# Attention output factors: broadcast by matmuls into PSUM in place of a round trip through DRAM

**Profile.** The page is one execution under the profiler, slowest core; times in us unless marked ns, Lnnn a source line. Parts: engine busy times, 40 slices in busy tenths (PEclk is TensorE's granted clock), DMA queues, the critical chain, the costliest instruction groups (busy, mean ns, idle before and its releaser), DMA issues.

```text
span 1400.6 us, 22064 instructions
## 1 busy us (share of the span) xinstructions
PE 1239.2 (88%) x7898; PEld 725.4 (52%) x7898; DVE 719.1 (51%) x1728; ACT 412.7 (29%) x931; POOL 233.3 (17%) x335
## 2 busy tenths in 40 slices
PE   4999999999989869988959999899998993999980
PEld 3455556767756534433435554676666662444330
DVE  0344436777834625553514453567786445455442
ACT  2111145766611201111111111567665110111101
POOL 1220021110121112211111001211111111111212
PEclk9899999999999979999969999999999996999995
DMA  9800188010052887999950005760113344899955
GB/s 346 303 15 1 62 302 240 17 47 17 16 177 80 318 358 262 351 375 358 312 174 14 1 1 180 271 153 16 48 31 97 130 153 167 325 372 367 336 179 181
DMA packets 75625, 250.48 MB, mean 179 GB/s; under 512 B 6551, under 2 KB 15392, under 8 KB 62896
## 3 DMA queue, kind: packets, MB, share of 16 engines
q1 hardware_dynamic: 56080, 183.26, 35.1%
q0 software_dynamic: 18976, 63.94, 15.9%
q10 hardware_dynamic: 432, 1.36, 0.2%
HBM read 219.12 MB, written 31.08 MB: 179 GB/s over the span
## 4 chain that ended last, share of the span: by engine, by line
PE 63%; DMA 20%; DVE 7%; issue 6%; DVEq 1%; ACT 1%; POOL 1%; SPq 0%; POOLq 0%; ACTq 0%
PE ps L1907 17%; DMA x_rows<-arena,idx 13%; PE ps L2098 10%; PE ps L1799 8%; PE ps L1981 8%; PE ps L2254 5%; PE ps L2034 5%; PE ps L1824 2%; PE ps L2296 2%; PE ps L2248 2%; DVE ring L1362 2%; DMA ring<-in_w_mod 2%; DMA ring<-in_w_in 1%; DMA x<-in_x_sample 1%; DMA hT_region<-h_rows,idx 1%
## 5 line engine op out<-in xcount | busy, mean ns | idle before, releaser
L1907 PE MATMUL ps<-ring,hT_region 128*128 128x512 f32 (+1 forms) x640 | 270.3, 578 | 3.4 <-ACT hT_region L990 3.4
L1907 PEld LDWEIGHTS ps<-ring,hT_region 128*128 128x128 f32 x640 | 120.9, 192 | 134.4 <-issue 133.9
L1362 DVE TENSOR_SCALAR_CACHE_REDUCE ring<-ps 128x768 f32<-128x768 f32 (+1 forms) x168 | 132.7, 820 | 95.5 <-PE ps L1981 77.6
L1044 ACT ACTIVATE ring<-ring,negm 128x768 f32<-128x768 f32 (+1 forms) x168 | 137.6, 820 | 26.8 <-DVE ring L1362 26.8
L2098 PE MATMUL ps<-ring,hT_region 128*128 128x384 f32 (+1 forms) x480 | 143.5, 454 | 0.0
L2254 PE MATMUL ps<-ring,hT_region 128*128 x272 | 127.2, 623 | 10.3 <-SPq L600 4.3
L1981 PE MATMUL ps<-arena,qT 64*128 64x384 f32 (+1 forms) x640 | 124.8, 507 | 8.5 <-DVE ring L1362 4.1
L2098 PEld LDWEIGHTS ps<-ring,hT_region 128*128 128x128 f32 x480 | 89.2, 190 | 42.9 <-issue 1.5
L2034 PE MATMUL ps<-work,arena 128*64 128x128 f32 x1600 | 105.0, 278 | 5.6 <-ACT work L1060 4.3
L1060 ACT ACTIVATE work<-ps 128x512 f32<-128x512 f32 x128 | 75.8, 592 | 89.1 <-PE ps L1799 89.1
L2034 PEld LDWEIGHTS ps<-work,arena 128*64 128x64 f32 x1600 | 85.9, 136 | 24.6 <-issue 14.3
(11 more groups left out here) (305 smaller groups left out, 1724.3 us busy)
## 6 DMA issues: line engine op xcount, KB each, us to landing
ring<-in_w_mod SPq DMA_DIRECT2D x24, 2048.0 KB, 10.5
ring<-in_moe_w_gate SPq DMA_DIRECT2D x32, 1024.0 KB, 11.6
ring<-in_moe_w_up SPq DMA_DIRECT2D x32, 1024.0 KB, 15.2
arena<-in_moe_w_down SPq DMA_DIRECT2D x32, 1024.0 KB, 14.3
ring<-in_w_in SPq DMA_DIRECT2D x6, 2048.0 KB, 20.2
arena<-mod_rows POOLq DMA_DIRECT2D x12, 512.0 KB, 5.7
arena<-fac_rows POOLq DMA_DIRECT2D x20, 256.0 KB, 4.4
x_rows<-x POOLq DMA_DIRECT2D x10, 512.0 KB, 3.1
```

The costliest lines, as they stand in the source:

```text
L1044: act.activation(v, v, ACT.Exp, bias=negm[:, 2 * (k % 3) + m:2 * (k % 3) + m + 1], scale=-1.0, accum_out=sums[:, c:c + 1]).then_inc(exp_do ...
L1362: ts(o_, i_, -pair_of(p)[4], None, ALU.mult, ALU.min, accum_out=col).then_inc(m_ready, 1)
L1907: last = mm(ps[:, b, 0:n], hT[:, c, t * P:(t + 1) * P], w[:, c, :], start=(c == 0), stop=(c == KC - 1))
```

**Old kernel.**

| | us |
|---|---|
| median of 3 runs | 1402.45 |
| lowest, highest | 1402.38, 1412.82 |
| the profiled execution, its own time | 1402.38 |
| its span in the profile | 1400.6 |
| PE busy (share of the span) | 1239.2 (88%) |
| DVE busy | 719.1 (51%) |
| ACT busy | 412.7 (29%) |
| POOL busy | 233.3 (17%) |
| PE busy from 248 to 402 us (layer 0, tiles 1 to 4 of attention) | 144.56 of 154.00 |
| DVE busy in the same stretch | 111.72 |
| PE busy from 402 to 460 us (layer 0, output projection) | 58.00 of 58.00 |

**Reference program.**

```python
def one(qblk):
    s = jnp.einsum('bqhgd,bkhd->bhgqk', qblk, k).astype(jnp.float32) * scale
    p = jax.nn.softmax(s, axis=-1)
    return jnp.einsum('bhgqk,bkhe->bqhge', p.astype(v.dtype), v)
...
o_d = rms_norm(o1.astype(jnp.float32) - lam * o2.astype(jnp.float32), diff_g) * (1.0 - lam_init)
...
o = jnp.concatenate([o_a, o_g, o_d], axis=-1)
return jnp.einsum('bse,ed->bsd', o, w_out)
```

**Patch.** The factors no longer leave the chip's core. TensorE multiplies each column of `fac`, repeated 64 times, with the identity, so that PSUM holds every factor already spread over the 64 partitions of its head: 16 matmuls that fill banks 4 and 5. VectorE multiplies `oT` straight from PSUM, in three products instead of two. The products of tile t-2 stand at pair 0 of tile t (before: the copy at pair 0, the products at pair 5); those of tile 3 come after the last step of attention, those of tile 4 after block (1, 1) of the output projection. The rest of the diff gives new names to semaphores (`p_fac`, `f_ss`, `f_rs`).

```diff
                 def factors(t):
...
-                def factors_out(t):
-                    pool.wait_ge(fT_copied, l * NT + t + 1)
-                    dma(fac_rows[l, t], facT).then_inc(s_fout, 16)
-
-                def factors_in(t):
-                    pool.wait_ge(s_fout, 16 * (l * NT + t + 1))
-                    if t >= 1:
-                        pool.wait_ge(oT_ready, l * NT + t)
-                    by_half = fac_rows[l, t].rearrange("(c m) n -> m c n", m=2)
-                    for m in range(2):
-                        dma(factors_of(t)[64 * m:64 * (m + 1)],
-                            by_half[m].unsqueeze(0).to_broadcast([64, KC, P])).then_inc(s_fin, 16)
...
-                def factors_copy(t):
-                    dve.wait_ge(r_done, l * NT + t + 1)
-                    cp(facT, ps[0:16, 4, 0:P]).then_inc(fT_copied, 1)
-
                 def normalise(t):
 
-                    dve.wait_ge(s_fin, 32 * (l * NT + t + 1))
-                    f = factors_of(t)
-                    o_ = oT[:, 0:6, t * P:(t + 1) * P]
-                    tt(o_, o_, f[:, 0:6, :], ALU.mult)
+                    dve.wait_ge(r_done, l * 2 * NT + 2 * t + 1)
+                    o_ = oT[:, 0:4, t * P:(t + 1) * P]
+                    tt(o_, o_, ps[:, 4, :].rearrange("p (c n) -> p c n", c=4), ALU.mult)
+                    dve.wait_ge(r_done, l * 2 * NT + 2 * t + 2)
+                    o_ = oT[:, 4:6, t * P:(t + 1) * P]
+                    tt(o_, o_, ps[:, 5, 0:256].rearrange("p (c n) -> p c n", c=2), ALU.mult)
                     o_ = oT[:, 6:8, t * P:(t + 1) * P]
-                    stt(o_, o_, df_col[:], f[:, 6:8, :], ALU.mult, ALU.mult).then_inc(oT_ready, 1)
+                    stt(o_, o_, df_col[:], ps[:, 5, 256:512].rearrange("p (c n) -> p c n", c=2),
+                        ALU.mult, ALU.mult).then_inc(oT_ready, 1)
...
                     if p == 0 and t >= 2:
-                        factors_copy(t - 2)
-                    if p == 5 and t >= 2:
                         normalise(t - 2)
...
-                    if t == 1:
-                        normalise(NT - 2)
                     x_add(t, 1)
                     if t == 1:
-                        factors_copy(NT - 1)
-                    if t == 3:
                         normalise(NT - 1)
...
                         if p == 9 and b == 0:
-                            pe.wait_ge(fT_copied, l * NT + t)
+                            pe.wait_ge(oT_ready, l * NT + t)
...
                 def factors_T(t):
 
                     pe.wait_ge(fac_ready, l * NT + t + 1)
-                    tr(ps[0:16, 4, 0:P], fac).then_inc(r_done, 1)
+                    for r in range(2):
+                        for q in range(4):
+                            u = 4 * r + q
+                            for m in range(2):
+                                last = mm(ps[64 * m:64 * (m + 1), 4 + r, q * P:(q + 1) * P],
+                                          fac[:, 2 * u + m:2 * u + m + 1].to_broadcast([P, 64]), ident[:],
+                                          start=True, stop=True)
+                        last.then_inc(r_done, 1)
...
                     if p == 0 and t >= 2:
                         pe.wait_ge(pt_evac[0], units_before(l, t - 1, 7, 0))
+                        pe.wait_ge(pt_evac[1], units_before(l, t - 1, 7, 1))
                         factors_T(t - 2)
```

More of the change, by code:

```diff
@@ L169, in trunk @@
     h_rows = scratch("h_rows", (P + NT * P, D))
-    fac_rows = scratch("fac_rows", (DEPTH, NT, 16, P))
     x_rows = [scratch(f"x_rows{l}", (P + NT * P, D)) for l in range(DEPTH)]
@@ L264, in trunk @@
         dctx = ckvT[:]
[L265 to L269, removed]
         sq = modrow[:, 768:1024]
@@ L411, in trunk @@
         ms_used = sem("ms_used")
+        p_fac = sem("p_fac")
         fac_ready = sem("fac_ready")
-        fT_copied = sem("fT_copied")
-        s_fout = sem("s_fout")
-        s_fin = sem("s_fin")
         r_done = sem("r_done")
@@ L455, in trunk @@
         eps_in = sem("eps_in")
+        f_ss = sem("f_ss")
+        f_rs = sem("f_rs")
         f_out = sem("f_out")
@@ L779, in factors @@
                 def factors(t):
+                    n = 2 * (l * NT + t)
                     pool.wait_ge(ms_used, l * NT + t + 1)
[L782 to L787, removed]
-                    pool.tensor_tensor(fac[:, 12:16], msv[:], rec1[:], ALU.mult).then_inc(fac_ready, 1)
-                def factors_out(t):
-                    pool.wait_ge(fT_copied, l * NT + t + 1)
-                    dma(fac_rows[l, t], facT).then_inc(s_fout, 16)
-                def factors_in(t):
-                    pool.wait_ge(s_fout, 16 * (l * NT + t + 1))
-                    if t >= 1:
-                        pool.wait_ge(oT_ready, l * NT + t)
-                    by_half = fac_rows[l, t].rearrange("(c m) n -> m c n", m=2)
-                    for m in range(2):
-                        dma(factors_of(t)[64 * m:64 * (m + 1)],
-                            by_half[m].unsqueeze(0).to_broadcast([64, KC, P])).then_inc(s_fin, 16)
+                    pool.tensor_tensor(msv[:], msv[:], rec1[:], ALU.mult).then_inc(p_fac, 1)
+                    pool.wait_ge(p_fac, n + 1)
+                    rsqrt(msv[:], msv[:], 4).then_inc(p_fac, 1)
+                    pool.wait_ge(p_fac, n + 2)
+                    pool.tensor_tensor(fac[:, 12:16], msv[:], rec1[:], ALU.mult).then_inc(fac_ready, 1)
                 for j in range(MOD_FIRST, N_MOD):
@@ L820, in _ @@
                         dma(gain_b, row_b(a["norm2_g"][l], D)).then_inc(s_a2, 16)
-                    if t >= 1:
-                        factors_out(t - 1)
-                        factors_in(t - 1)
                     squares(t)
@@ L831, in _ @@
                 rows(b2b, 3, s_bcast)
-                factors_out(NT - 2)
-                factors_in(NT - 2)
                 squares(NT - 1)
@@ L855, in _ @@
                     x_store(t)
-                    if t == 1:
-                        factors_out(NT - 1)
-                    if t == 2:
-                        factors_in(NT - 1)
                 x_store(NT - 1)
@@ L917, in _ @@
             for t in range(NT):
-                pool.wait_ge(ss1_ready, DEPTH * NT + t + 1)
-                rsqrt(rsf[:, t:t + 1], ssf[:, t:t + 1], 1).then_inc(rs1_ready, 1)
+                pool.wait_ge(f_ss, t + 1)
+                rsqrt(rsf[:, t:t + 1], ssf[:, t:t + 1], 1).then_inc(f_rs, 1)
             pool.wait_ge(s_once, 144)
@@ L978, in final_sums @@
                 act.activation(work[:, 1024 * (t % 2):1024 * (t % 2 + 1)], x_t[t], ACT.Square, scale=D ** -0.5,
-                               accum_out=ssf[:, t:t + 1]).then_inc(ss1_ready, 1)
+                               accum_out=ssf[:, t:t + 1]).then_inc(f_ss, 1)
                 act.drain()
@@ L1199, in final_scale @@
                 dve.wait_ge(s_once, 144)
-                dve.wait_ge(rs1_ready, DEPTH * NT + t + 1)
+                dve.wait_ge(f_rs, t + 1)
                 stt(x_t[t], x_t[t], rsf[:, t:t + 1], gain_f, ALU.mult, ALU.mult).then_inc(f_out, 1)
@@ L1405, in mean_squares @@
                     if t >= 1:
-                        dve.wait_ge(r_done, l * NT + t)
+                        dve.wait_ge(r_done, l * 2 * NT + 2 * t)
                     dve.reciprocal(fac[:, 0:12], s_[:, 0:12])
```

**Effect.** The kernel now needs 1.1% more time.

The kernel after the change takes 1419.57 us (median of 7 runs, 1415.65 to 1424.67), the kernel before 1402.45 us (7 runs). The ratio is 1.0109, with a 95% interval from 1.0082 to 1.0138: slower by 1.1%, or 12 to 19 us. In a second set the same two kernels took 1415.72 and 1403.93 us (6 and 11 runs), ratio 1.0085, [1.0066, 1.0104]. The first profiled execution after took 1415.01 us, its span is 1413.3 us (before: 1400.6).

The account below looks back on a forecast made before the run. The prediction took TensorE as the bound inside a tile and VectorE's chain of waits at the turns between query tiles. Its terms, 9.6 + 1.7 - 1.0 = +10.3 on 1402.45, gave about 1412.5 us, range 1405 to 1417.

Parts of the forecast that it names:

- The direction: Whole kernel: slower, 1402.45 to about 1412.5 us; chances 0.03 faster by over 1%, 0.79 within 1%, 0.18 slower by over 1%.
- The turns are VectorE's: three products for one copy, about 1.2 us at each of eight, +9.6.: Turns between query tiles, both layers: VectorE's three PSUM products replace a 0.27 us copy, about 1.2 us more each, +9.6 us.
- TensorE's matmuls hide behind VectorE at the turns.: Four turns of each layer: TensorE's 16 matmuls, about 1.0 us, replacing a 0.28 us transpose, hide behind VectorE.
- 16 matmuls are 16/24 of 1.53 us, 1.0 us; for the last tile +0.9 a layer.: Last tile, in the TensorE-bound output projection: the matmuls show, about +0.9 us a layer, +1.7 us in all.
- The round trip through DRAM is off the path but for one wait of layer 0, -1.0.: Factors' write and broadcast read go; only in layer 0 did they delay GpSimd's squares, idling TensorE 0.99 us: -1.0 us.
- All else stays.: Stages the change doesn't touch: no term in the sum, which put +10.3 us on the whole kernel's 1402.45.

**Why the prediction was wrong.**

The prediction forecast 1412.5 us, from 1405 to 1417; measured were 1419.57 us, and 1415.72 in the second set. The direction was right.

The main cause of the loss, with its number: the change puts a broadcast on TensorE and three products on VectorE at the turns between query tiles. At three of the four turns of each layer both engines lie on the path that sets the end, at the fourth VectorE alone. The eight turns cost 8.5 us, the broadcast of the last tile in the TensorE-bound output projection 3.6 us, and 1.1 us comes back from a wait: 11.0 us in all, the same to 0.01 us in two traces of the kernel after, out of 12 to 17 us measured.

- *The turns are VectorE's: three products for one copy, about 1.2 us at each of eight, +9.6.* The size held roughly, 1.05 to 1.13 at seven of them and 0.98 at one. The products took 1.40 us from the first start to the last end and stand where the copy of 0.27 us stood.
- *TensorE's matmuls hide behind VectorE at the turns.* This step failed. With the matmuls alone added to the kernel before, and nothing for VectorE, the inner turns already grew by 1.13 to 1.34 us, and VectorE stood idle for 1.33 us waiting for the scores. With the products alone they grew by 1.04 to 1.25, with both by 1.18 to 1.39. Each is enough, and the costs overlap. With the change in place and each of its matmuls issued twice, the inner turns grew by another 1.4 to 1.8 us for 1.8 us of added matmuls. Only at the fourth turn of a layer did the step nearly hold: there the matmuls alone added 0.39 us and the products alone 1.16. The trace before had shown it. These are the scores of the turn, which end at 306.67, where the copy ends at 306.70:

```profile
305.11 1.56 PE L1981 MATMUL ps<-arena,qT 64*128 64x384 f32 x8 [0.49 <-DVE ring L1362]
```

TensorE had 0.49 us of idle time ahead of these scores and no more. The change puts 1.92 us of matmuls in the place of 0.28 us of transposition, which by this estimate from the rows leaves some 1.15 us over; in the trace after, the scores start 1.03 us later than the row maxima allow. The error did not show in the sum, since two costs that overlap pay as one; it would show at once for whoever tried to win the time back on VectorE alone.

- *16 matmuls are 16/24 of 1.53 us, 1.0 us; for the last tile +0.9 a layer.* This term of the sum was mis-sized by two. The row "x24" holds 12 matmuls of fp32, each in two rows, so 16 matmuls are 32 rows and took 1.92 to 1.97 us. The last tile cost 1.78 us a layer, 3.6 in all and not 1.7. The subtraction was loose too: 1.0 less the 0.28 of the transposition is 0.7 and not 0.9. The size is also why the matmuls did not hide: 1.0 us from 304.34 on would have ended 0.25 us after the scores' old start at 305.11. The Trainium skill ("FP8 and Floating Point Precision", TensorE Precision Notes) has fp32 pass the array four times. The output projection agrees: 8 matmuls of 384 columns took 5.16 us in the chain of waits, where an estimate from four passes, with one column in each cycle of 2.4 GHz, gives 5.12. The broadcast does not: the same estimate gives 3.41 us for its 16 matmuls of 128 columns, whose weights are 64 columns wide, and they took 1.92 to 1.97. The measurement decides there.
- *The round trip through DRAM is off the path but for one wait of layer 0, -1.0.* The size held, 1.10 us. But the wait was not the round trip's for certain: with the matmuls alone or the products alone added, and the round trip kept, it closed as well. There GpSimd waited 5.98 and 5.43 us for its write of the factors to land, and 7.40 us in the trace before. That this term came out is in part luck.
- *All else stays.* The sum set 10.3 us on the whole kernel and had no term for stages that the change doesn't touch. For the stages that it touches 10.3 against 11.0 is close, by two errors that nearly cancel: 1.1 too much at the turns, 1.9 too little at the last tile. Between the layers TensorE's idle time was 5.6 to 5.8 us longer, and the stage took 4.2 to 4.5 us more in both traces. When TensorE's program was moved by some 198 instructions, with the change in place, the idle time was 6.63 us, as before the change (6.80), and the stage 178.15 us (before 177.5). The kernel's time stayed where it was (1416.41 us), so this term alone is not shown to be what took the time beyond the range.

What stays open: the rest between the stages' sum and the runs, and with it why the first set lies beyond the range and the second within it. In the first trace after, whose own time of 1415.01 us lies within the range, the span grew by 12.7 us: 11.0 in the two stretches, 4.5 between the layers, and -2.8 elsewhere. Of the last, the end of the kernel, from the last indirect store on, was 2.7 us shorter, and 2.5 us shorter in the second trace after. With the program moved it was not (31.3 us, before 30.4), so it may depend on the program's place as well, the other way round; that is not shown. Other stages change from trace to trace, also with stretches of half clock (1.2 GHz): one stage ahead of the change took 61.43 us at full clock in the trace before and in the second after, and 63.06 us with 3.4 us of half clock in the first after. The median of the first set, 1419.57, lies 3.9 us above that of the second, for one and the same kernel, and no run here says why.

**What to carry to other kernels.**

When two engines reach a meeting point within a few tenths of a microsecond of each other, both are on the path: work moved from a third engine onto either lengthens it, and what is saved on one alone comes back as idle time on it. Before an fp32 matmul is priced from a row of the profile, count how many rows the source's matmuls make there; here an fp32 transposition made one and an fp32 matmul two. Relief for an engine or a queue that nothing waits for (here 8 us of GpSimd's time in each stretch) is worth only the waits that end on it, and such a wait may close by itself once another part of the schedule moves.

**What the runs showed of the hardware.**

TensorE's idle time at the start of the second layer depends on where its program stands: 6.80 and 6.82 us with the program of before, 12.64 and 12.38 with the change, 6.63 with the change and about 198 tiny instructions more ahead of it, and 9.42, 10.43 and 7.01 with three other programs, each time released by TensorE's own sequencer. A change that adds matmuls can so cost 4 us in a stage that it doesn't touch. In the time of the whole kernel this was not seen to come back: 1416.41 us with the program moved, 1415.72 without.

In two traces of the same kernel the attention and output stretches, of 167.59 and 167.71 us, came out the same to 0.01 us at a granted clock of 1.00, while others differed: the one ahead of the attention stretch by 1.6 us (63.06 and 61.43, with 3.4 us of half clock in the longer), the one from the output projection to the last indirect store of layer 0 by 2.2 us (283.63 and 285.78).
